# The last expert job of a streaming encoder: its scatter, the final norm and the output, by rows of tokens in place of tiles of features

### Which function is being tuned?

```python
def rmsnorm(x, g):
    x32 = x.astype(jnp.float32)
    y = x32 * lax.rsqrt(jnp.mean(x32 * x32, axis=-1, keepdims=True) + EPS)
    return (y * g.astype(jnp.float32)).astype(x.dtype)

def moe(h, w_router, b_router, w1, w3, w2):
    logits = jnp.einsum('...d,de->...e', h, w_router).astype(jnp.float32) + b_router.astype(jnp.float32)
    top_v, top_i = lax.top_k(logits, TOP_K)
    top_w = jax.nn.softmax(top_v, axis=-1)
    combine = jnp.einsum('...k,...ke->...e', top_w, jax.nn.one_hot(top_i, N_EXPERTS, dtype=jnp.float32))
    y = None
    for e in range(N_EXPERTS):
        term = combine[..., e:e + 1].astype(h.dtype) * swiglu(h, w1[e], w3[e], w2[e])
        y = term if y is None else y + term
    return y

def reference(...):
    ...
    for l in range(DEPTH):
        ...
        xp = xp + yp
        xs = xs + ys
        hp = rmsnorm(xp, norm_ffn_g[l])
        hs = rmsnorm(xs, norm_ffn_g[l])
        ...
            xp = xp + moe(hp, moe_router[i], moe_router_b[i], moe_w1[i], moe_w3[i], moe_w2[i])
            xs = xs + moe(hs, moe_router[i], moe_router_b[i], moe_w1[i], moe_w3[i], moe_w2[i])
    y_prompt = rmsnorm(xp, final_norm_g)
    y_sample = rmsnorm(xs, final_norm_g)
```

### What was edited?

The last job's scatter goes by rows of tokens. Three groups of 128 tokens are taken (0 to 127, 128 to 255 and, overlapping, 160 to 287), each in two halves of 512 features, in PSUM banks 0 to 5. x is turned into the banks by transposing products that leave the sum open: four of the six ahead of the last down product, two behind it. The last half of the last down product goes by halves of y, so that the first half is told as ready ahead of the second. Scatter products of `turned` and y then add to the banks. ScalarE squares each bank with a sum along the row; sum, root and reciprocal work on one value for each token. VectorE multiplies four banks by the gain (loaded by SyncE, the same row to all 128 partitions, from the last pair on), ScalarE and VectorE scale the rows, and SyncE issues three transfers of rows (128, 128 and 32 tokens) in place of GpSimd's one. The additions to x, the eight tile squares, the `mean` product and the norm by tiles of the last norm go.

```diff
@@ -213,8 +213,6 @@
     g.add([("htok", n, hf) for hf in range(2) for n in range(3)] + [("logits",), ("counts",)])
-    g.next = 0
-    g.add([("norm", 4)])
     return g.at
@@ -233,14 +231,15 @@
 FIRST_GROUPS = 9
-PREP, EVEN, GATHER, SLOT_W, ODD, ODD_TAIL = 0, 2, 10, 18, 19, 10
+PREP, EVEN, GATHER, SLOT_W, ODD = 0, 2, 10, 18, 19
+LAST_ROWS = 0, P, TOK - P
...
 def encoder(nc, x_t, vecs, w_in, cache_k_t, cache_v, ws_t, bs, g_v, bias_rev, w_branch, w_out,
-            w1, w3, w2, router, router_b, e_w1, e_w3, e_w2, y_t, k_t, v_rows, z_state, vn_rows):
+            w1, w3, w2, router, router_b, e_w1, e_w3, e_w2, fin_row, y_rows, k_t, v_rows, z_state, vn_rows):
     f32, i32 = mybir.dt.float32, mybir.dt.int32
@@ -386,6 +385,10 @@
         y_lo, at = over("y_lo", at, D, h_end)
+        out_rows_flat, at = over("out_rows", rows_at, 3 * D, rows_end, f32)
+        out_rows = out_rows_flat[:, :].rearrange("p (n d) -> p n d", n=3)
+        fin_gain, at = over("fin_gain", at, D, rows_end, f32)
+        row_sq, at = over("row_sq", at, 512, rows_end, f32)
@@ -488,7 +491,16 @@
-        y_out = sem("y_out")
+        fin_loaded = sem("fin_loaded")
...
@@ -650,6 +662,8 @@
                         down(p, u - 1, e, piece_no(u, 4))
+            sp.wait_ge(he_ready, last_pair * DT + DT)
+            sp.dma_start(fin_gain[:, :], fin_row.broadcast_to([P, D])).then_inc(fin_loaded, 16)
             e = expert_of(last_pair * 2)
@@ -661,6 +675,13 @@
             down(last_pair, PAIR_UNITS - 1, e, piece_no(PAIR_UNITS, 0))
+            sp.wait_ge(act_rows, 2)
+            sp.dma_start(y_rows[0:P, :], out_rows[:, 0, :]).then_inc(out_done, 16)
+            sp.wait_ge(dve_rows, 2)
+            sp.dma_start(y_rows[P:2 * P, :], out_rows[:, 1, :]).then_inc(out_done, 16)
+            sp.wait_ge(act_rows, 3)
+            sp.wait_ge(dve_rows, 3)
+            sp.dma_start(y_rows[SEQ:TOK, :], out_rows[P - DEC:P, 2, :]).then_inc(out_done, 16)
@@ -754,10 +775,7 @@
                     bias_tiles(1)
-            pool.wait_ge(y_out, DT)
-            pool.dma_start(y_t.rearrange("(k p) t -> p k t", p=P), h[:, :, :]).then_inc(out_done, 16)
-
-            pool.wait_ge(out_done, 16)
+            pool.wait_ge(out_done, 48)
             pool.wait_ge(rows_stored, 32)
@@ -988,10 +1006,10 @@
-            def y_rounded(p, job):
+            def y_rounded(p, job, halves=(0, 1)):
                 act.wait_ge(x_ready, p * (2 * DT) + (MIXER_SUMS + DT * job))
-                for hf in range(2):
+                for hf in halves:
                     nc.scalar.activation(y_hi[:, hf * 512:(hf + 1) * 512], psum[:, 6 + hf, :], ACT.Copy).then_inc(y_high, 1)
@@ -1040,11 +1058,25 @@
             hidden_rounded(last_pair, PAIR_UNITS - 1)
+            nc.scalar.activation(rs[:, 5, 0:1], eps[:, 0:1], ACT.Sqrt)
+            act.wait_ge(y_first, 1)
+            y_rounded(last_pair, 1, (0,))
             act.wait_ge(piece_used, last_pair * PAIR + PAIR)
-            y_rounded(last_pair, 1)
-            for k in range(DT):
-                square(4, k, last_pair)
-            root(4)
+            y_rounded(last_pair, 1, (1,))
+            for hf in range(2):
+                for n in range(3):
+                    act.wait_ge(rows_full, 3 * hf + n + 1)
+                    if hf or n:
+                        act.wait_ge(rows_squared, 3 * hf + n)
+                    nc.scalar.activation(row_sq[:, :], psum[:, 2 * n + hf, :], ACT.Square,
+                                         accum_out=rs[:, hf, n:n + 1]).then_inc(rows_squared, 1)
+            act.wait_ge(rows_summed, 1)
+            nc.scalar.activation(rs[:, 3, :], rs[:, 2, :], ACT.Sqrt, scale=1.0 / D, bias=eps[:, 0:1]).then_inc(rows_root, 1)
+            act.wait_ge(rows_rstd, 1)
+            act.wait_ge(rows_gained, 4)
+            for n, hf in ((0, 0), (0, 1), (2, 0)):
+                c = slice(hf * 512, (hf + 1) * 512)
+                nc.scalar.activation(out_rows[:, n, c], out_rows[:, n, c], ACT.Copy, scale=rs[:, 4, n:n + 1]).then_inc(act_rows, 1)
@@ -1589,10 +1621,31 @@
             y_rest(last_pair, 1)
-            for j in range(DT):
-                add_tile(last_pair, FIRST_GROUPS + ODD_TAIL + j, j)
-            dve.wait_ge(x_ready, last_pair * (2 * DT) + (MIXER_SUMS + 2 * DT))
-            norm(4, VEC_FIN, y_out)
+            dve.wait_ge(fin_loaded, 16)
+
+            def gained(n, hf):
+
+                dve.wait_ge(rows_squared, 3 * hf + n + 1)
+                c = slice(hf * 512, (hf + 1) * 512)
+                nc.vector.tensor_tensor(out_rows[:, n, c], psum[:, 2 * n + hf, :], fin_gain[:, c], ALU.mult).then_inc(rows_gained, 1)
+
+            def finished(n, hf):
+
+                c = slice(hf * 512, (hf + 1) * 512)
+                nc.vector.scalar_tensor_tensor(out=out_rows[:, n, c], in0=psum[:, 2 * n + hf, :], scalar=rs[:, 4, n:n + 1],
+                                               in1=fin_gain[:, c], op0=ALU.mult, op1=ALU.mult).then_inc(dve_rows, 1)
+
+            for n, hf in ((0, 0), (1, 0), (2, 0), (0, 1)):
+                gained(n, hf)
+            dve.wait_ge(rows_squared, 6)
+            nc.vector.tensor_tensor(rs[:, 2, :], rs[:, 0, :], rs[:, 1, :], ALU.add).then_inc(rows_summed, 1)
+            dve.wait_ge(rows_root, 1)
+            nc.vector.reciprocal(rs[:, 4, :], rs[:, 3, :]).then_inc(rows_rstd, 1)
+            dve.wait_ge(rows_rstd, 1)
+            dve.wait_ge(rows_gained, 2)
+            nc.vector.tensor_scalar(out_rows[:, 1, 0:512], out_rows[:, 1, 0:512], rs[:, 4, 1:2], None, ALU.mult).then_inc(dve_rows, 1)
+            finished(1, 1)
+            finished(2, 1)
@@ -1900,7 +1953,7 @@
-            def down_piece(p, u, half, c):
+            def down_piece(p, u, half, c, by_half=False):
@@ -1909,13 +1962,26 @@
                 hi, lo = piece_view(e_hi[c % BUFS], 2), piece_view(e_lo[c % BUFS], 2)
-                for q in range(2):
-                    b = slice((2 * half + q) * P, (2 * half + q + 1) * P)
-                    for i, (left, right) in enumerate(((hid_hi, hi), (hid_hi, lo), (hid_lo, hi))):
-                        for hf in range(2):
-                            ins = nc.tensor.matmul(psum[:, 6 + hf, :], left[:, b], right[:, q, hf * 512:(hf + 1) * 512],
-                                                   start=(first and q == 0 and i == 0), stop=(last and q == 1 and i == 2))
-                ins.then_inc(piece_used, 1)
+
+                def products(q, i, hf):
+
+                    left, right = ((hid_hi, hi), (hid_hi, lo), (hid_lo, hi))[i]
+                    return nc.tensor.matmul(psum[:, 6 + hf, :], left[:, (2 * half + q) * P:(2 * half + q + 1) * P],
+                                            right[:, q, hf * 512:(hf + 1) * 512],
+                                            start=(first and q == 0 and i == 0), stop=(last and q == 1 and i == 2))
+
+                if by_half:
+                    for hf in range(2):
+                        for q in range(2):
+                            for i in range(3):
+                                ins = products(q, i, hf)
+                        ins.then_inc((y_first, piece_used)[hf], 1)
+                else:
+                    for q in range(2):
+                        for i in range(3):
+                            for hf in range(2):
+                                ins = products(q, i, hf)
+                    ins.then_inc(piece_used, 1)
@@ -1982,16 +2048,30 @@
                 unit(last_pair, u, tail=True)
+            def last_rows(n, hf):
+
+                for q in range(4):
+                    nc.tensor.matmul(psum[:, 2 * n + hf, q * P:(q + 1) * P], x[:, 4 * hf + q, LAST_ROWS[n]:LAST_ROWS[n] + P],
+                                     ident[:, :], start=(q == 0), stop=False, is_transpose=True)
+
+            def last_scatter(n, hf):
+
+                c, left = slice(hf * 512, (hf + 1) * 512), turned[:, 1, LAST_ROWS[n]:LAST_ROWS[n] + P]
+                nc.tensor.matmul(psum[:, 2 * n + hf, :], left, y_hi[:, c], start=False, stop=False)
+                nc.tensor.matmul(psum[:, 2 * n + hf, :], left, y_lo[:, c], start=False, stop=True).then_inc(rows_full, 1)
+
             turn_hidden(last_pair, PAIR_UNITS - 1)
+            pe.wait_ge(x_ready, last_pair * (2 * DT) + (MIXER_SUMS + DT))
+            for n, hf in ((0, 0), (0, 1), (1, 1), (2, 0)):
+                last_rows(n, hf)
             for half in range(2):
-                down_piece(last_pair, PAIR_UNITS - 1, half, piece_no(PAIR_UNITS, half))
-            pe.wait_ge(y_low, last_pair * 4 + 4)
-            pe.wait_ge(x_ready, last_pair * (2 * DT) + (MIXER_SUMS + DT))
-            for j in range(DT):
-                if j >= 3:
-                    pe.wait_ge(x_ready, last_pair * (2 * DT) + (MIXER_SUMS + DT + j - 2))
-                scatter(FIRST_GROUPS + ODD_TAIL + j, 1, j)
-            mean(4)
+                down_piece(last_pair, PAIR_UNITS - 1, half, piece_no(PAIR_UNITS, half), by_half=(half == 1))
+            last_rows(1, 0)
+            last_rows(2, 1)
```

(20 more changed lines are left out.)

### What did one profiled run look like?

How to read it: one execution, slowest core, us unless ns; L and a number is a source line. 1 busy time by engine, 2 the same in 40 slices (tenths; PEclk the granted TensorE clock), 3 DMA queues, 4 the chain that set the end, 5 groups by cost and what they waited for, 6 DMA issues and landing times.

```text
span 1848.7 us, 27402 instructions
## 1 busy us (share of the span) xinstructions
PE 1784.2 (97%) x10460; PEld 1591.7 (86%) x10460; DVE 1416.7 (77%) x1483; ACT 1092.6 (59%) x1055; POOL 73.3 (4%) x100
## 2 busy tenths in 40 slices
PE   7999999999999999969999999999999999999995
PEld 7899999999998999957888888888888888888884
DVE  6575667777765855568889798898898987988984
ACT  4354445333445344447777777777777777777773
POOL 1241000000000400000000000000000000000000
PEclk9999999999999999979999999999999999999998
DMA  9845645554543535348999999999999999999990
GB/s 346 262 142 165 190 160 160 163 179 146 174 152 126 160 115 170 135 152 305 375 366 346 330 366 348 373 355 336 348 353 368 366 345 329 361 356 370 354 366 26
DMA packets 253025, 487.07 MB, mean 263 GB/s; under 512 B 8000, under 2 KB 97120, under 8 KB 252640
## 3 DMA queue, kind: packets, MB, share of 16 engines
q1 hardware_dynamic: 247504, 466.64, 72.2%
q0 software_dynamic: 4336, 17.46, 2.7%
q10 hardware_dynamic: 1056, 1.18, 0.2%
HBM read 477.38 MB, written 7.88 MB: 262 GB/s over the span
## 4 chain that ended last, share of the span: by engine, by line
issue 66%; PE 27%; DVE 3%; ACT 2%; POOL 1%; DMA 0%; DVEq 0%; POOLq 0%; ACTq 0%
PE psum L1770 8%; PE psum L1772 8%; PE psum L1771 8%; POOL attn L748 1%; DVE w_lo L1081 1%; ACT attn L868 1%; PE psum L1746 0%; PE psum L1745 0%; PE psum L1744 0%; ACT w_hi L782 0%; DMA vec<-in_vecs 0%; PE psum L1634 0%; DVE attn L1187 0%; ACT h_hi L792 0%; POOL attn L744 0%
## 5 line engine op out<-in xcount | busy, mean ns | idle before, releaser
L1373 DVE TENSOR_TENSOR e_lo<-ring,e_hi 128x2048 fp32r<-128x2048 f32 x224 | 512.3, 2291 | 91.9 <-ACT e_hi L970 91.2
L970 ACT ACTIVATE e_hi<-ring 128x2048 fp32r<-128x2048 f32 x224 | 429.4, 1918 | 185.9 <-PE psum L1916 93.3
L1081 DVE TENSOR_TENSOR w_lo<-ring,w_hi 128x1024 fp32r<-128x1024 f32 x218 | 267.3, 1232 | 166.9 <-ACT w_hi L782 165.3
L1770 PE MATMUL psum<-h_hi,w_hi 128*128 128x288 f32 x1248 | 373.9, 300 | 19.2 <-DVE w_lo L1081 17.3
L1771 PE MATMUL psum<-h_lo,w_hi 128*128 128x288 f32 x1248 | 370.5, 297 | 0.0
L1772 PE MATMUL psum<-h_hi,w_lo 128*128 128x288 f32 x1248 | 369.3, 296 | 0.0
L1898 PE MATMUL psum<-e_hi,he_hi 128*128 128x512 f32 x896 | 356.2, 398 | 0.2 <-ACT he_lo L976 0.2
L782 ACT ACTIVATE w_hi<-ring 128x1024 fp32r<-128x1024 f32 x218 | 230.0, 1058 | 209.9 <-PE psum L1772 192.8
L1900 PE MATMUL psum<-e_hi,he_lo 128*128 128x512 f32 x896 | 351.9, 393 | 0.0
L1899 PE MATMUL psum<-e_lo,he_hi 128*128 128x512 f32 x896 | 351.4, 392 | 0.0
L1373 DVE TENSOR_TENSOR e_lo<-spare,e_hi 128x2048 fp32r<-128x2048 f32 x112 | 256.3, 2289 | 37.5 <-ACT e_hi L970 37.4
(11 more groups left out here) (286 smaller groups left out, 2000.5 us busy)
## 6 DMA issues: line engine op xcount, KB each, us to landing
ring<-in_e_w SPq DMA_DIRECT2D x224, 1024.0 KB, 5.7
spare<-in_e_w SPq DMA_DIRECT2D x112, 1024.0 KB, 5.5
ring<-in_w_in SPq DMA_DIRECT2D x56, 1024.0 KB, 5.1
ring<-in_w SPq DMA_DIRECT2D x33, 1024.0 KB, 5.4
ring<-in_w_branch SPq DMA_DIRECT2D x12, 1024.0 KB, 5.1
ring<-in_w_out SPq DMA_DIRECT2D x8, 1024.0 KB, 5.2
bias_ext<-attn POOLq DMA_DIRECT2D x2, 2048.0 KB, 9.6
bias<-bias_ext POOLq DMA_DIRECT2D x2, 1536.0 KB, 14.2
```

Source lines behind the costliest of these rows:

```text
L970: nc.scalar.activation(e_hi[c % BUFS][:, :], expert_ring[s][:, 0:PIECE_W], ACT.Copy).then_inc(piece_rounded, 1)
L1081: nc.vector.tensor_tensor(low, src, high.bitcast(f32), ALU.subtract).then_inc(split, 1)
L1373: nc.vector.tensor_tensor(e_lo[buf][:, :], expert_ring[s][:, 0:PIECE_W], e_hi[buf][:, :].bitcast(f32), ALU.subtract).then_inc(piece_split, 1)
L1770: nc.tensor.matmul(bank(name), high, src[0][:, k, :], start=(k == 0), stop=False)
```

### What were the times without the change?

| | |
|---|---|
| median of 3 runs | 1851.99 us (1850.62 to 1852.60) |
| profiled execution, its own time | 1850.58 us |
| profiled execution, span | 1848.7 us |
| PE busy | 1784.2 us, 97% of the span |
| DVE busy | 1416.7 us, 77% |
| ACT busy | 1092.6 us, 59% |
| POOL busy | 73.3 us, 4% |
| mean rate of the transfers | 263 GB/s, 487.07 MB in all |
| last down product ends | 1823.59 us from the span's start |
| span ends | 1848.7 us |

### What was predicted before the run?

TensorE was taken as the limit until the last 32 us, where engines work one after another. 7.2 us saved less 0.8 us lost gave 6.4; 0.4 off for hops, forecast 1846.0 us, range 1843.6 to 1848.7 us.

### Did it help?

Change in run time: -0.46%.

| | before | after |
|---|---|---|
| median of 5 runs | 1851.99 us | 1843.60 us (1842.39 to 1844.33) |
| ratio, 95% interval | | 0.9954 (0.9939 to 0.9968) |
| profiled execution, its own time | 1850.58 us | 1843.60 us |
| profiled execution, span | 1848.7 us | 1841.9 us |
| PE, DVE, ACT busy | 1784.2, 1416.7, 1092.6 us | 1784.5, 1412.5, 1095.9 us |

The kernel became faster by 8.4 us, 0.46% (0.32% to 0.61%). The busy times moved by 4.2 us at most; what became shorter is the end, where one engine waits for another.

The account below looks back on a forecast made before the run.

Parts of the forecast that it names:

- The down product starts about 0.8 us later: Ahead of the last down product: 16 turns of x take about 2.3 us, idle time is 1.51 us, so 0.8 us lost.
- From the rounding to the first transfer: Behind the rounding of y's second half: turns, scatter, squares, statistics and scaling take about 8.2 us, where it was 15.4 us.
- They should land some 5.1 us after the first ... and the ending stays: At the output: three transfers carry the same 1.15 MB, landing 5.1 us after the first starts; the ending is unchanged.
- The 0.4 us taken off for hops between engines: At the kernel's end: 0.4 us deducted from the forecast saving of 6.4 us for hops between engines.
- The price for the root: In the last norm's statistics: sum, root and reciprocal of three values each were priced at about 1.0 us together.
- The gain row: In the weight loading: 0.5 MB more, 1.4 us of transfer at 362 GB/s, which the ring should hide.
- The transfer share of 1.00: From 1600 to 1800 us: TensorE is the limit; transfers, though their share is 1.00, run several pieces ahead of it.
- the new wait: In the queue of the weights, ahead of the gain row's load: the queue could stop there.
- the way to a slower kernel: Weight queue stops, ring runs dry for a unit of about 17 us, time about 1863 us; chance of slower 0.04.

### Why the prediction had the direction right and the size too small

The main cause of the gain is the statistics of the last norm: the sum of squares, the root and the reciprocal. The kernel before summed squares over features with a product that reached 2.9 us behind the last square, then took a root and a reciprocal over 288 values in each partition (0.50 and 1.95 us). The kernel after sums along the rows while it squares, and root and reciprocal work on 3 values (0.30 and 0.17 us). From the last square to the point where the reciprocal is ready it takes 0.78 us where it took 5.53, which is 4.75 us less. In all, 8.06 us were saved in the stretch from the four products that turn the last hidden values (the hidden turns, ahead of everything that was changed) to the end. When the reciprocal and seven of the eight products of the sum were left out of the kernel before, and nothing else was changed, that stretch fell by 3.66 us. ScalarE's table load then ended 0.45 us behind the sum and held the root back by as much.

The other parts by the two traces, in order of size:

- Scaling and issue take 2.46 us less. Two engines share the scaling, four of the six banks were multiplied by the gain while the squares ran, and the first transfer goes while the rest is scaled.
- From the rounding of y to the first scatter it is 1.44 us less, because half of y is ready early and the first scatter waits for that half only.
- Landing and ending (from the last landing to the end of the span) take 0.63 us less, the way from the hidden turns to the rounding 0.06 less.
- Scatter with squares gives back 1.28: six squares with a read of the sum and a wait come 0.78 us apart. The sum along the rows is part of that price: scatter, squares and statistics together are 3.47 us shorter, still the largest part.

Tests undid some of it alone. Rounding both halves of y together cost 0.86 us, of which 0.77 lie between rounding and scatter; issuing the transfers only when all rows were done cost 0.52 us. The sharing of the scaling between two engines and the early product with the gain were not tested by themselves; their part is read from rows only.

The forecast was 1846.0 us, 6.0 us below before. Measured were 1843.60, at the lower edge of the range, 8.4 us below. The mechanism, a shorter chain behind the last down product, was right; the sum had two terms mis-sized, and a deduction that was not needed. Step by step:

- "The down product starts about 0.8 us later", for the 16 turns of x (transposing products) put ahead of it: this is the step that failed, a term mis-sized. The down product starts 2.10 us behind the hidden turns in both kernels, so 0 us were lost. The price was taken from a row of four turns, 0.60 us (four times that is 2.4, the forecast put 2.3). But a single turn shows as 0.27 us while the starts lie 0.11 us apart, (1.91 - 0.27) / 15, so the length of a merged row counts the tail of its last turn in. The 16 starts run from 1817.45 to 1819.08, and the down product starts at 1819.11. That is 0.14 us behind the low part of the hidden values, which it waits for, and in the kernel before it was 0.15 us: the 16 turns just fit into the wait. With these turns moved behind the down product the end came 1.64 us later, which shows that they were free in front.
- From the rounding to the first transfer 8.2 us were forecast, where it was 15.4; measured were 8.07 us. The total is right in part by luck, as its terms missed both ways: the eight turns behind the product held the scatter back by 0.60 us where 1.2 was counted; the first scatter pair took 0.75 us, not 0.55; the squares 4.6, not 4.2; statistics 0.78, not 1.0; scaling 1.36, not 1.2.
- "They should land some 5.1 us after the first ... and the ending stays": a second term mis-sized. From the first issue to the last landing it was 4.55 us, and the ending was 0.08 shorter. The 5.1 us was measured on a transfer issued by GpSimd; with SyncE as the issuer in the kernel before, the same 1152 KB landed in 4.6 us, and the stretch shrank by 0.90 us in all.
- The 0.4 us taken off for hops between engines was not needed. The 2.06 us between the forecast 6.0 and the 8.06 saved are 0.86 for the turns (0.8 forecast as lost, 0.06 gained), 0.63 for landing and ending, 0.4 for hops and 0.17 for the way from rounding to transfer. What is left to the 8.4 us of the medians is within the spread of the runs.
- The price for the root silently took ScalarE's table to be in place. It was, because the change also runs a root on one value before the end; without it the load of 1.28 us fell behind the last square and cost 1.02 us. The Trainium skill, "ScalarE activation tables: per-element evaluation and per-set limits", in the section "What a function is on this engine", says that functions of different sets lie one load of 1283 ns apart; the trace agrees, with 1.28 us.
- The gain row was hidden, as expected: it landed 6.7 us after its issue, and TensorE was busy for the whole 200.00 us from 1600 to 1800 us. The transfer share of 1.00 doesn't show by itself that the weights run ahead, as the forecast read it; the trace does: between 1600 and 1640 us ScalarE's rounding of the pieces waited for TensorE (12.5 us in all), and the profile shows none that waited for a transfer. The weights did not run dry at the new wait, so the way to a slower kernel was not taken.

For the transfer, the Trainium skill's page "DMA: Bandwidth & Descriptors", section "Anatomy of one DMA", fits about 2.0 us and the bytes at 436 GB/s for one issued by GpSimd. For 1.18 million bytes that is an estimate of 4.7 us; here GpSimd's took 5.1 and SyncE's 4.6, and the measurements decide.

### What carries over to other kernels?

At the end of a kernel, where the engines work one after another, look at how many values per partition each step of a norm works on: a sum kept once for each row made root and reciprocal nearly free here (0.30 and 0.17 us), while a sum spread to all partitions paid for a wide root and a wide reciprocal (0.50 and 1.95 us). Price short products by the distance of their starts, not by the length of a merged row, before charging them to an idle gap. A table load that hides behind one step can come to light when that step is shortened, as it did here in two of the tests; a root on one value, run ahead of the end, took it off the path (1.02 us).

### What did the runs show of the hardware?

- A square with a sum along the row shows as two instructions, 0.60 us and 0.19 to 0.20 us for the read of the sum; in a chain, with a wait between, six come 0.78 us apart.
- A reciprocal of VectorE over 128x288 takes 1.95 us, where the product of two 128x288 operands and a scalar takes 0.44 (3.52 us for eight); over 128x3 it takes 0.17.
- Transposing 128x128 products in fp32 start 0.11 us apart in a chain, though a single one shows as 0.27 us.
- A transfer issued by SyncE went out 0.03 us behind its releaser and landed after 4.6 us; the same one by GpSimd went out after 0.30 us and landed after 5.1 us.
